# A two-layer hybrid decoder step: router logits by padded weights in four column groups, per-layer product spread over the router's steps, scatters in pairs

## What was changed

The router's weights are padded from 8 to 32 columns and loaded into the tile `wsm` in layer 1. They become the stationary operand in four 32-column groups, each holding the sum of two of the eight feature tiles; ScalarE copies the 128 x 320 partial sums out and three products with a constant selection add the four groups and turn them to token rows. Of the per-layer product's eight tiles five come before the router's products, one behind the partial sums, and two (into another bank) behind the rank products; ScalarE's copies move with them. The transposes of u come behind the logits, and expert 0's selection matrix is built before the count and the overflow flag. The scatter of the previous expert's pieces is done two at a time, in every second round, ahead of the second half of the round, and VectorE adds the two pieces ahead of its product of that round.

```diff
--- before.py
+++ after.py
@@ -146,7 +146,6 @@
         u = sb("u", [128, KT, T])
         BR = sb("BR", [128, 4, 2, T])
         wsm = sb("wsm", [128, KT, 32])
-        wr = sb("wr", [128, KT, NE])
 
         NT = 640
         N_MIX = 11 * NT + 6 * XPW + 12 * T + 4 * NT + 13 * NT
@@ -286,11 +285,11 @@
         gat_mul, warm_set = sem("gat_mul"), sem("warm_set")
         ple_pe, ple_ev = sem("ple_pe"), sem("ple_ev")
         pads = Steps(sem("pads"), "zero")
-        utok_pad = sem("utok_pad")
+        utok_pad, wr_in = sem("utok_pad"), sem("wr_in")
         dn_dve = sem("dn_dve")
-        rt_pe = Steps(sem("rt_pe"), "utok logit rank")
+        rt_pe = Steps(sem("rt_pe"), "part logit utok0 utok1 utok2 rank")
         rt_dve = Steps(sem("rt_dve"), "lg max idx idf d s r w2 oh0 oh1 M ohw comb rk0 rk1 RK cnt flag")
-        rt_act = Steps(sem("rt_act"), "utok0 utok1 utok2 e")
+        rt_act = Steps(sem("rt_act"), "part e utok0 utok1 utok2")
 
 
         def xpart(n, _a=[0]):
@@ -359,6 +358,12 @@
             return N_X + e * N_X + released(i)
         N_OUTS = [0]
 
+        def ple_bank(l, t):
+
+            return Q0 if l and t >= 6 else Q1
+
+        UTOK = (Q0, Q2, Q1)
+
         def adds(m):
 
             return (m + 1) // 40 * 32 + max(0, (m + 1) % 40 - 8)
@@ -424,7 +429,6 @@
                 load(n, slabs[n])
                 if n == 2:
                     sp.dma_start(cst[:, N_HEAD:], cst_d[:, N_HEAD:]).then_inc(consts_in, 16)
-                    sp.dma_start(wr[:], wr_d).then_inc(consts_in, 16)
             for e in range(NE):
                 load_expert(e)
 
@@ -469,6 +473,9 @@
 
                 pool.wait_ge(*gd_dve.at(l, f"s{NPB - 1}"))
                 store(o_gdn_p[l], Sp[:, NPB % 2, :, 0:64])
+                if l == DEPTH - 1:
+                    pool.wait_ge(*gp_pe.at(l, "part"))
+                    pool.dma_start(wsm[:], wr_d).then_inc(wr_in, 16)
 
                 pool.wait_ge(*gd_dve.at(l, "ss"))
                 store(o_gdn_s[l], stg[:])
@@ -495,7 +502,7 @@
                 pool.dma_start(pt, pT[l]).then_inc(ple_in, 16)
             pool.wait_ge(out_sem, 16 * N_OUTS[0])
 
-        N_CONSTS = 16 * 2
+        N_CONSTS = 16
         PER_L_IN = 16 * 8
 
 
@@ -595,15 +602,16 @@
                     linear(n4 + t // 2, t % 2, PJ[:, t % 2, 0:T], u, norm=None if t else 3 * l + 2)\
                         .then_inc(slab_done if t % 2 else gat_pe, 1)
 
-                def ple_products(n):
-
-                    pe.wait_ge(ple_in, 16 * (l + 1))
-                    take(n)
-                    for t in range(KT):
+                def ple_products(n, t0, t1):
+
+                    if t0 == 0:
+                        pe.wait_ge(ple_in, 16 * (l + 1))
+                        take(n)
+                    for t in range(t0, t1):
                         if t >= 2:
                             pe.wait_ge(ple_ev, 8 * l + t - 1)
                         for k_ in range(2):
-                            last = mmul(Q1[:, t % 2, 0:T], slab2(n)[:, k_, t * 128:(t + 1) * 128], pt[:, k_, :],
+                            last = mmul(ple_bank(l, t)[:, t % 2, 0:T], slab2(n)[:, k_, t * 128:(t + 1) * 128], pt[:, k_, :],
                                         start=(k_ == 0), stop=(k_ == 1))
                         last.then_inc(slab_done if t == KT - 1 else ple_pe, 1)
 
@@ -970,7 +978,7 @@
                         if s or j:
                             norm_tile(3 * l + 1, 2 * s + j - 1)
                 norm_tile(3 * l + 1, KT - 1)
-                ple_products(n2 + N_OUT)
+                ple_products(n2 + N_OUT, 0, 5 if l else KT)
                 n3 = n2 + N_OUT + 1
 
                 def swiglu(n3):
@@ -1103,9 +1111,10 @@
                                 hid_turn(main, e, 1, r - 1, 1 - bank)
                             if e and r == 1:
                                 sel_turn(main, e - 1, 1)
+                            if e and r and r % 2 == 0:
+                                scatter(main, e - 1, 1, r - 2)
+                                scatter(main, e - 1, 1, r - 1)
                             half_round(main, e, 1, r, 1, bank)
-                            if e and r:
-                                scatter(main, e - 1, 1, r - 1)
                         if e < NE - 1:
                             pe.wait_ge(main["hid"], e * RND + RND + RND - 1)
                             gather(main, e + 1, 1, 1 - bank)
@@ -1137,18 +1146,26 @@
                     n4 = n3 + N_FF
                 else:
 
+                    pe.wait_ge(wr_in, 16)
+                    for half in range(2):
+                        for g in range(4):
+                            k = 4 * half + g
+                            u_ready(3 * l + 1, k)
+                            last = mmul(PJ[32 * g:32 * g + 32, 1, 0:T], wsm[:, k, :], u[:, k, :], start=(half == 0), stop=(half == 1))
+                    last.then_inc(*rt_pe.did(0, "part"))
+                    ple_products(n2 + N_OUT, 5, 6)
+                    pe.wait_ge(*rt_act.at(0, "part"))
                     for t, (t0, t1) in enumerate(TT):
-                        if t == 1:
-                            pe.wait_ge(ple_ev, 8 * (l + 1))
+                        last = mmul(PJ[0:t1 - t0, 0, t * 8:(t + 1) * 8].rearrange("p (g i) -> p g i", i=2), selt[:, t0:t1],
+                                    SEL[:, :, 0:4].rearrange("p i g -> p g i"), start=True, stop=True)
+                    last.then_inc(*rt_pe.did(0, "logit"))
+
+                    for t, (t0, t1) in enumerate(TT):
+                        if t == 2:
+                            pe.wait_ge(ple_ev, 8 * l + 6)
                         for k in range(KT):
-                            u_ready(None if t else 3 * l + 1, k)
-                            last = nc.tensor.transpose((Q0, Q1, Q2)[t][0:t1 - t0, k // 4, (k % 4) * 128:(k % 4 + 1) * 128], u[:, k, t0:t1], ID[:, :])
-                    last.then_inc(*rt_pe.did(0, "utok"))
-
-                    for t, (t0, t1) in enumerate(TT):
-                        for k in range(KT):
-                            last = mmul(PJ[0:t1 - t0, 0, t * 8:(t + 1) * 8], u[:, k, t0:t1], wr[:, k, :], start=(k == 0), stop=(k == KT - 1))
-                    last.then_inc(*rt_pe.did(0, "logit"))
+                            last = nc.tensor.transpose(UTOK[t][0:t1 - t0, k // 4, (k % 4) * 128:(k % 4 + 1) * 128], u[:, k, t0:t1], ID[:, :])
+                        last.then_inc(*rt_pe.did(0, f"utok{t}"))
                     pe.wait_ge(*rt_dve.at(0, "M"))
 
                     M = rt[:, :, 28:36]
@@ -1160,12 +1177,15 @@
                     for t, (t0, t1) in enumerate(TT):
                         last = mmul(PJ[:, 1, 24:32], ONES[0:t1 - t0, :], M[0:t1 - t0, t, :], start=(t == 0), stop=(t == 2))
                     last.then_inc(*rt_pe.did(0, "rank"))
+                    pe.wait_ge(*rt_act.at(0, "utok0"))
+                    ple_products(n2 + N_OUT, 6, KT)
                     pe.wait_ge(*rt_act.at(0, "utok2"))
                     pe.wait_ge(utok_pad, 1)
-                    pe.wait_ge(*rt_dve.at(0, "flag"))
+                    pe.wait_ge(ple_ev, 8 * (l + 1))
 
                     start(main)
                     experts()
+                    pe.wait_ge(*rt_dve.at(0, "flag"))
                     with pe.If(pe.value_load(flag[0:1, 0:1], min_val=0, max_val=1)):
                         pe.wait_ge(main["hadd"], (NE + 1) * KT)
                         start(over)
@@ -1468,12 +1488,18 @@
                 norm(3 * l + 1)
 
                 n3 = BASE[l] + N_PROJ + N_GATED + N_OUT + 1
-                for t in range(KT):
+                if l:
+                    av(warm[:, :], warm[:, :], ACT.Exp)
+
+                def take_ple(t):
                     if t == KT - 1:
                         act.wait_ge(slab_done, n3)
                     else:
                         act.wait_ge(ple_pe, 7 * l + t + 1)
-                    av(plep[:, t, :], Q1[:, t % 2, 0:T], ACT.Copy).then_inc(ple_ev, 1)
+                    av(plep[:, t, :], ple_bank(l, t)[:, t % 2, 0:T], ACT.Copy).then_inc(ple_ev, 1)
+
+                for t in range(5 if l else KT):
+                    take_ple(t)
 
                 def take_xg(x, e, c0, bank):
                     act.wait_ge(x["xg_pe"], e + (c0 + 1))
@@ -1554,12 +1580,17 @@
                             act.wait_ge(ff_dve, c - 1)
                         av(ffs[:, c % 2], (Q0, PJ)[c % 2][:, :, 0:T], ACT.Silu).then_inc(ff_act, 1)
                 else:
-                    act.wait_ge(*rt_pe.at(0, "utok"))
-                    for t, (t0, t1) in enumerate(TT):
-                        av(utok[0:t1 - t0, t, :].rearrange("p (a c) -> p a c", a=2), (Q0, Q1, Q2)[t][0:t1 - t0, :, :], ACT.Copy)\
-                            .then_inc(*rt_act.did(0, f"utok{t}"))
+                    act.wait_ge(*rt_pe.at(0, "part"))
+                    av(selt[:, :], PJ[:, 1, 0:T], ACT.Copy).then_inc(*rt_act.did(0, "part"))
+                    take_ple(5)
```

(20 more changed lines are left out.)

## What the kernel has to compute

```python
def moe_swiglu(x, w_router, wg, wu, wd):
    logits = (x @ w_router).astype(F32)
    top_v, top_i = lax.top_k(logits, TOP_K)
    top_w = jax.nn.softmax(top_v, axis=-1)
    combine = jnp.einsum('blk,blke->ble', top_w, jax.nn.one_hot(top_i, N_EXPERTS, dtype=F32)).astype(x.dtype)
    y = jnp.zeros_like(x)
    for e in range(N_EXPERTS):
        y = y + combine[..., e:e + 1] * swiglu(x, wg[e], wu[e], wd[e])
    return y
...
    for l in range(DEPTH):
        ...
        mix, new = mixer_block(rmsnorm(h, prm['g_mix'][l]), st, wl, lb_all[l])
        h = h + mix
        u = rmsnorm(h, prm['g_ffn'][l])
        j = l // 2
        if l % 2 == 0:
            h = h + swiglu(u, prm['w_ff_gate'][j], prm['w_ff_up'][j], prm['w_ff_down'][j])
        else:
            h = h + moe_swiglu(u, prm['w_router'][j], prm['w_ex_gate'][j], prm['w_ex_up'][j], prm['w_ex_down'][j])
        pg = jax.nn.sigmoid(rmsnorm(h, prm['g_ple'][l]) @ prm['w_ple_gate'][l])
        h = h + pg * (p[l] @ prm['w_ple'][l])
```

## The kernel as it stood

| what | value |
|---|---|
| median of 3 runs | 2412.71 us |
| profiled execution | 2411.27 us (span 2409.4 us) |
| PE busy | 2255.9 us (94%) |
| weight loads (PEld) busy | 1529.5 us (63%) |
| DVE busy | 574.8 us (24%) |
| ACT busy | 411.0 us (17%) |
| DMA | 426.51 MB, mean 177 GB/s |
| chain that ended last | PE 90%, DVE 7%, ACT 2% |

### One profiled run, no edit

The page is one execution under the profiler, slowest core; times in us unless marked ns, Lnnn a source line. Parts: engine busy times, 40 slices in busy tenths (PEclk is TensorE's granted clock), DMA queues, the critical chain, the costliest instruction groups (busy, mean ns, idle before and its releaser), DMA issues.

```text
span 2409.4 us, 51415 instructions
## 1 busy us (share of the span) xinstructions
PE 2255.9 (94%) x23818; PEld 1529.5 (63%) x23818; DVE 574.8 (24%) x1240; ACT 411.0 (17%) x867; POOL 24.8 (1%) x48
## 2 busy tenths in 40 slices
PE   7998988899999999998988799999999999999987
PEld 5766665566776766766665566665566656666555
DVE  4443442341000024443442342001000010100103
ACT  3212420111000013212520212111111111110111
POOL 0000000000000000000000000000000000000000
PEclk9999988899999999998988899999999999999998
DMA  6221111143333333221112135698988989899850
GB/s 249 82 87 47 66 59 64 57 154 123 122 122 114 132 122 140 85 73 61 53 63 72 53 120 193 230 392 318 351 334 316 377 308 358 330 342 346 311 232 22
DMA packets 64557, 426.51 MB, mean 177 GB/s; under 512 B 7792, under 2 KB 10096, under 8 KB 20304
## 3 DMA queue, kind: packets, MB, share of 16 engines
q1 hardware_dynamic: 60224, 409.66, 45.3%
q0 software_dynamic: 3424, 12.76, 1.4%
q10 hardware_dynamic: 688, 0.72, 0.1%
HBM read 415.54 MB, written 7.58 MB: 176 GB/s over the span
## 4 chain that ended last, share of the span: by engine, by line
PE 90%; DVE 7%; ACT 2%; issue 1%; DMA 0%; DVEq 0%; ACTq 0%
PE PJ L530 31%; PE Q L1035 16%; PE Q L530 8%; PE Q L1063 5%; PE Q L1064 4%; PE Q L1036 3%; PE PJ L627 3%; PE Q L542 2%; PE Q L1081 2%; PE Q L1012 2%; PE Q L515 1%; PE Q L537 1%; PE PJ L1044 1%; PE Q L606 1%; PE Q L789 1%
## 5 line engine op out<-in xcount | busy, mean ns | idle before, releaser
L530 PE MATMUL PJ<-u,ring 128*128 128x320 f32 x2400 | 700.2, 448 | 19.6 <-DVE u L1595 15.9
L530 PEld LDWEIGHTS PJ<-u,ring 128*128 128x128 f32 x2400 | 468.9, 197 | 226.2 <-issue 44.3
L1035 PE MATMUL Q<-ring,mix 128*32 128x256 f32 (+1 forms) x4224 | 292.9, 361 | 0.9 <-ACT mix L1480 0.9
L1036 PE MATMUL Q<-mix 128*32 128x256 f32 (+1 forms) x1344 | 283.3, 363 | 0.0
L1035 PEld LDWEIGHTS Q<-ring,mix 128*32 128x32 f32 x4224 | 167.7, 110 | 80.6 <-DVE mix L2139 12.7
L1036 PE MATMUL Q<-ring,mix 128*32 128x256 f32 (+1 forms) x960 | 199.0, 362 | 0.0
L1035 PE MATMUL Q<-mix 128*32 128x256 f32 (+1 forms) x2688 | 190.5, 364 | 0.0
L2139 DVE TENSOR_TENSOR mix<-mix,Q 128x256 f32<-128x256 f32 (+1 forms) x72 | 28.7, 399 | 672.9 <-PE Q L1036 402.2
L1036 PEld LDWEIGHTS Q<-mix 128*32 128x32 f32 x1344 | 141.3, 109 | 11.1
L530 PE MATMUL Q<-u,ring 128*128 128x320 f32 x544 | 147.4, 432 | 0.0
L1035 PEld LDWEIGHTS Q<-mix 128*32 128x32 f32 x2688 | 104.4, 109 | 64.7 <-DVE mix L2139 8.3
(11 more groups left out here) (383 smaller groups left out, 2238.4 us busy)
## 6 DMA issues: line engine op xcount, KB each, us to landing
ring<-in_slabs_dram SPq DMA_DIRECT2D x123, 1024.0 KB, 4.8
ring<-in_xslabs_dram SPq DMA_DIRECT2D x110, 1024.0 KB, 7.1
mix<-in_xslabs_dram SPq DMA_DIRECT2D x106, 1024.0 KB, 7.6
ring<-in_xslabs_dram SPq DMA_DIRECT2D x38, 768.0 KB, 5.5
mix<-in_xslabs_dram SPq DMA_DIRECT2D x26, 768.0 KB, 5.9
sts<-in_st_ssd_dram POOLq DMA_DIRECT2D x2, 1024.0 KB, 8.8
out_ssd_s_dram<-sts POOLq DMA_DIRECT2D x2, 1024.0 KB, 4.1
cst<-in_cst_dram SPq DMA_DIRECT2D x1, 1678.0 KB, 14.8
```

Of the source, the lines that this page charges most:

```text
L530: last = mmul(out, w[:, k - k0, j * 128:(j + 1) * 128], rhs[:, k, :], start=(start and k == k0), stop=(stop and k == k1 - 1))
L1035: mmul(out[TW * t:TW * t + TW, :], xg[:, k, TW * t:TW * t + TW], wa[:, k, :], start=(k == 0), stop=(k == KT - 1))
L1036: last = mmul(out[3 * TW:, :], xg[:, k, TW * a:TW * a + TW], wb[:, k, :], start=(k == 0), stop=(k == KT - 1))
```

## Measured

New time over old: 0.9892, so faster.

The change took 2387.79 us (median of 3 runs, 2379.11 to 2388.65) against 2412.71 us: ratio 0.9892, 95% interval 0.9848 to 0.9937. Measured again later it took 2388.49 us against 2408.63 us, 20.1 us less: ratio 0.9911, interval 0.9889 to 0.9933. The profiled execution has a span of 2385.8 us against 2409.4 us, 23.6 us less.

The account below looks back on a forecast made before the run. Router bound by TensorE and VectorE waiting for each other in turn, experts by TensorE. 2412.7 - 9 (router) - 8 (scatter) = 2395.7, say 2395 us, range 2387 to 2405.

Parts of the forecast that it names:

- 9 us to the router: Router: gather moves forward to about 1501.5 from 1510.44, which removes 9 us.
- 8 us to the scatter: Expert rounds: scattering pieces in pairs removes 28 of 56 weight-load breaks, at 0.3 us each, 8 us.
- 28 of 56 breaks at 0.3 us: Scatter in the expert rounds: pairs take away 28 of 56 idle breaks of the weight loads, 8 us.
- logits at about 1492.3: Router: padded products end at 1490.5; a one-tile copy (0.45 us) and three narrow products then bring the logits.
- M (VectorE's mask of each token's two experts) after 3.6 us: Router after the logits: 4.50 us less the 0.91 us memset, with the transposes fitting under it.
- gather 5.9 us behind the first rank product: Router, rank to gather: 6.7 us before, less 0.8 us for the count and the flag.
- about 1501.5: End of the router: forecast start of the gather, against 1510.44 before; removes 9 us.
- the last two per-layer tiles fit under VectorE's steps: Router behind the rank products: these tiles fit under the ranks' VectorE steps, with the gather at about 1501.5.
- the clock falls again and gives nothing: Router: the clock, 0.51 already before, is expected to fall again, so no gain from it.
- The feared other side: First expert outruns its loads, starting 7 us later, deficit never made up at low clock: 2417 us; chance of slower 0.04.
- the five slots beyond the ring: Expert loading: slots beyond the ring are released some 7 us later than before.
- the first rounds hide it: Start of the experts: the first three rounds of about 7 us hide the some 7 us later slot release.

## Looking back

### Why the prediction was right in direction and too small

**Size.** The change took 2387.79 us against 2412.71 us (ratio 0.9892, interval 0.9848 to 0.9937), a gain of 24.9 us by the medians. The forecast was 2395 us, a gain of 17.7 us, with a range of 2387 to 2405 us; the ratio times the time before is 2386.7 us, just below it. The direction was right, the size too small. The forecast gave 9 us to the router and 8 us to the scatter; the two profiled executions show 10.0 us and 15.2 us. Measured again later, the change gained 20.1 us (ratio 0.9911).

**Main cause of the gain: the scatter.** Before, each scattered piece stood alone between products on 32-column groups, and TensorE's weight loads idled 20.8 us over 56 such pieces, 0.37 us each. The change put the pieces directly behind the transposes of the hidden rows, full-array work that had its own break already, and none of these breaks is left in the rounds. The weight loads overlap the products, so not all of their idle time counts: a whole expert took 100.39 us instead of 102.74 us where nothing disturbed it, 0.29 us for each of its eight pieces. The seven experts with their end took 15.2 us less. Not all of this is the scatter: with single pieces put back at the old place under the new router the same stretch took 820.0 us, 1.9 us less than the 821.9 us before, so the scatter's own part by that trace is 820.0 - 806.7 = 13.3 us. The forecast counted 28 of 56 breaks at 0.3 us, as if only the pairing counted, and did not see that the change of place removes the others. That is the step that failed: 8 us forecast, 13 to 15 us measured. The price of a break was about right (0.29 us), its count was not (56 gone instead of 28). Pairs put back at the old place kept 28 breaks in the rounds, 10.0 us, and a turn of 101.4 us, 1.35 us less than before, which times seven is 9.4 us, near the forecast 8 us: the count of what pairing gives was right, and it was about half of the story. Single pieces at the new place had a turn of 100.42 us, so the place alone gives everything. With single pieces at the old place the kernel took 2397.60 us against 2407.74 us, which leaves the router's part alone. That the breaks come from the change of array shape is read from the rows: the transposes of the hidden rows have the same break, 23.8 us over 64, before and after; no run altered the shape at one place. The Trainium skill, "TensorEngine Tiling (Array Packing)", section "Key Properties", says that changing the tiling mode drains TensorE, while a change of tile within a mode does not; the traces agree with the first half, with 0.37 us of idle weight loads ahead of each change from 32-column groups to the full array here.

**The router's path to the gather.** Steps of the forecast: logits at about 1492.3, that is 8.9 us behind the first per-layer product; M (VectorE's mask of each token's two experts) after 3.6 us; gather 5.9 us behind the first rank product. Measured: VectorE reads the logits 9.4 us behind that product (17.1 us before); the first rank product follows 3.28 us later (3.27 us before, without the memset); from there to the gather it is 7.65 us (6.66 us before). The last step failed by 1.8 us, and the forecast's own steps add up to 1501.8, not to about 1501.5. It was forecast that the last two per-layer tiles fit under VectorE's steps; at the low clock they took 4.11 us, twice what they take at full clock (2.42 us where it stayed whole), and the gather started 1.38 us after them. Only 0.48 us of that lies before the end of the last copy (1504.69); what fills the other 0.9 us, in which TensorE's program raises its semaphores for the experts, no run separates. So the gather started 6.75 us earlier, not 9 us: 27.07 us before, 20.32 us after. With all eight tiles ahead of the router it started just as early, 20.01 us, so spreading them did not shorten this path here; in the one execution in which the clock stayed whole the spread tiles let it start at 18.59 us. With the padding taken back and the logits narrow again it started at 23.34 us: 3.0 us later, some 1.8 us of it because those products fell into a stretch of low clock.

**The clock.** It was forecast that the clock falls again and gives nothing. It fell, but for 3.4 us (1500.4 to 1503.8 at 1.2 GHz) and not for the 17 us of before (1500.2 to 1517.3). Before, TensorE idled 4.50 us for M, within which the clock fell, and 2.90 us for the selection, and the first 6.9 us of the gather ran at the low clock: 8.89 us from its start to its copy, against 5.60 us after. That is 3.3 us, which the forecast had put at nothing, and the router's sum is 6.75 + 3.29 = 10.0 us. So it is luck that the router came near the forecast 9 us: the path gave 2.2 us less than was forecast, and the clock made up for it. The clock is in the path too: the rank products took 2.23 us at the whole clock instead of 3.76 us, and the late tiles 1.7 us more at the low one. With all eight tiles ahead of the router the low stretch was 6.8 us, the copy 2.3 us later than in the change. That would make the spread tiles worth 2.3 us, but it rests on one execution, and with the change's router code itself the low stretch was 3.4 us four times and once absent. What the late transposes, the memset moved ahead (0.91 us between the logits and VectorE's first read in the kernel before) and the selection built ahead of the flag each give was not taken apart by a run.

**Loads.** The feared other side was that the five slots beyond the ring fill later and expert 0 outruns its loads, up to 2417 us. Their loads are issued 19.5 us behind the first per-layer product (9.4 us before), 10 us later where 7 us were forecast, and keep the DMA engines 0.99 busy in the first 20 us of the gather and the rounds (0.25 before). Still expert 0 went from its copy to the next in 67.91 us (68.17 us before), and TensorE shows no wait for a load there. The forecast that the first rounds hide it held, though the delay was 3 us longer than forecast.

### What to carry to other kernels

Count the changes between array shapes on TensorE, not the instructions: work on the full array that is sprinkled between packed 32-column products should be put next to other full-array work, even if it is only a transpose; here the place gave all 2.35 us per expert and pairing by itself 1.35 us. In a stretch where TensorE and VectorE wait for each other, start VectorE's chain as early as possible; independent work put behind it must be priced at the low clock if the clock is low there, and can then cost as much as it saves (the late tiles: 4.11 us instead of 2.42 us). When a stretch with idle TensorE is shortened, look at the stretch behind it too, where the low clock may end earlier, as it did for this gather (5.60 us instead of 8.89 us to its copy).

### What the runs showed of the hardware that was not expected

The low clock did not depend on the router's code alone. With the same router code it lasted 3.4 us in four profiled executions and did not show at all in a fifth (single pieces at the new place), whose late per-layer tiles took 2.42 us instead of 4.11 us and whose copy came 24.20 us behind the first per-layer product instead of 25.9 us. Ahead of the router the work is the same in the change and all its variants, yet the first per-layer product started between 1479.45 and 1486.78 us, with different stretches of low clock ahead of it (from 360 to 480 us the granted clock was 0.87 in the kernel that started there at 1479.45 and 0.84 in the kernel before). So a difference of a few us between single executions says little here; distances between two marks in the same trace say more, though in the router they too moved by 1.7 us with the clock.
